# Gathering V rows by token groups, and summing them with 128x32 matmuls in four column strips

## The edit

The rows of `v` are gathered in another order: one gather now holds all 16 picks of eight tokens (8 x 16 = 128 rows), where it held one pick of 128 tokens. For this the expert numbers of a head are spread by a mask (`numbered`) and turned by a small matmul with a constant (`turn_numbers`), copied by ScalarE (`take_turned`), and copied once more by GpSimd as the list of the `v` gathers. The weights are spread the same way by one 128x512 matmul (`spread_ps`), copied to SBUF by ScalarE, and used as sixteen 128x32 operands: gather n adds into the 32 PSUM partitions of its strip (n % 4), so four gathers in a row go to four strips of the array. The 128x128 diagonals go away, and so does the share of the last head's sum that VectorE took. The constants are made by VectorE ahead of the second normalization.

```diff
@@ -234,9 +233,14 @@
         norm2 = T1[:, 1024:2048]
         zeros = T2[:, 1024:1536]
         unread = v3(MODS, 2, D)
-        diag = v3(SM, PK, P)
+        mask8, group8 = gqk[:, 0:8], gqk[:, 16:32]
+        spread, place, ei_v = AI[:, 4096:4608], AI[:, 4608:5120], AI[:, 5120:5632]
+        weighted = T2[:, 1792:1920]
+        numbered = [T2[:, 1920:2048], onorm[:, :]]
         next_products = aw[:, 3 * PK:4 * PK]
         sums = PS[:, BANKS:BANKS + 2, :]
+        spread_ps, turned_ps = PS[:, 0, :], PS[:, 1, 0:PK]
+        COLUMNS = [4 * (n % 4) + n // 4 for n in range(PK)]
...
@@ -451,42 +458,61 @@
 
 
                 pool.tensor_copy(now, ei[:, bass.ds(head * PK, PK)]).then_inc(idx_set, 1)
-                pool.wait_ge(idx_set, head + 1)
+                pool.wait_ge(idx_set, 2 * head + 1)
                 return now
 
-            def gather(src, k, now, slot, arrived):
+            def take_turned(head, parity):
+                now = idx_now[:, (2 + parity) * PK:(3 + parity) * PK]
+                pool.wait_ge(turned_ready, head + 1)
+                pool.sem_inc(slot_free, 1)
+                pool.tensor_copy(now, ei_v[:, bass.ds(head * PK, PK)]).then_inc(idx_set, 1)
+                pool.wait_ge(idx_set, 2 * head + 2)
+                return now
+
+            def gather(src, col, slot, arrived):
                 pool.sem_inc(slot_free, 1)
                 pool.indirect_dma_start(
                     rows[:, slot, :], None, src[0],
-                    bass.IndirectOffsetOnAxis(ap=now[:, k:k + 1], axis=0)).then_inc(arrived[slot], 16)
+                    bass.IndirectOffsetOnAxis(ap=col, axis=0)).then_inc(arrived[slot], 16)
 
             def gather_head(head, parity):
                 now = take_numbers(head, parity)
-
-                for src, used, n in ((peer_u, v_used, 1 - PK), (peer_v, u_used, 1)):
-                    for k in range(PK):
-
-                        pool.wait_ge(used, PK * head + k + n)
-                        gather(src, k, now, k, row_in)
-
-
...
+                for k in range(PK):
+                    pool.wait_ge(v_used, PK * head + k + 1 - PK)
+                    gather(peer_u, now[:, k:k + 1], k, row_in)
+                now = take_turned(head, parity)
+                for n, g in enumerate(COLUMNS):
+                    pool.wait_ge(u_used, PK * head + n + 1)
+                    gather(peer_v, now[:, g:g + 1], n, row_in)
+
+
+            now = take_numbers(0, 0)
             pool.wait_ge(filled, fills[("qry", 7)] + 1)
             for n in range(2 * PK):
                 if n == PK:
-                    numbers.append(take_numbers(1, 1))
+                    now = idx_now[:, PK:2 * PK]
+                    pool.wait_ge(route_step, 2 * ROUTE_STEPS)
+                    pool.tensor_copy(now, ei[:, PK:2 * PK]).then_inc(idx_set, 1)
+                    pool.wait_ge(idx_set, 2)
                 if n >= EARLY:
                     pool.wait_ge(u_used, n - EARLY + 1)
-                gather(peer_u, n % PK, numbers[n // PK], n % EARLY, early_in)
+                gather(peer_u, now[:, n % PK:n % PK + 1], n % EARLY, early_in)
 
             for n in range(2 * PK):
+                if n % PK == 0:
+                    head = n // PK
+                    now = idx_now[:, (2 + head) * PK:(3 + head) * PK]
+                    pool.wait_ge(turned_ready, head + 1)
+                    pool.tensor_copy(now, ei_v[:, head * PK:(head + 1) * PK]).then_inc(idx_set, 1)
+                    pool.wait_ge(idx_set, 3 + head)
                 if n < EARLY:
                     pool.wait_ge(u_used, 2 * PK - EARLY + n + 1)
                 elif n == EARLY:
                     pool.wait_ge(filled, fills[("qry", 15)] + 1)
                 elif n >= PK:
                     pool.wait_ge(v_used, n - PK + 1)
-                gather(peer_v, n % PK, numbers[n // PK], n % PK, row_in)
+                g = COLUMNS[n % PK]
+                gather(peer_v, now[:, g:g + 1], n % PK, row_in)
             with pool.Fori(1, NB * PH // 2) as i:
                 for u in range(2):
@@ -706,21 +732,24 @@
                                      ps[:, 0:2, :], ACT.Copy)
                 nc.scalar.activation(AI[:, 0:4096].rearrange("p (b j n) -> p b j n", b=2, j=16)[:, :, j, :],
                                      ps[:, 2:4, :], ACT.Copy).then_inc(act_read, 1)
+            def take_turned(i):
+
+                act.wait_ge(turned_done, i + 1)
+                act.sem_inc(turn_seen, 1)
+                nc.scalar.activation(ei_v[:, bass.ds(i * PK, PK)], turned_ps, ACT.Copy).then_inc(turned_ready, 1)
+
             def weigh(i, more, products=aw[:, 0:PK]):
 
                 act.wait_ge(u_used, i * PK + PK)
                 nc.scalar.activation(aw[:, PK:2 * PK], products, ACT.Gelu).then_inc(gelu_ready, 1)
-                act.wait_ge(weights_set, i + 1)
-                for k in range(PK):
-
-
-                    if products is next_products:
-                        act.wait_ge(v_used, k + 1)
-                    nc.scalar.activation(diag[:, k, :], ident[:, :], ACT.Copy,
-                                         scale=aw[:, 2 * PK + k:2 * PK + k + 1]).then_inc(diag_ready, 1)
+                act.wait_ge(spread_done, i + 1)
+                nc.scalar.activation(spread, spread_ps, ACT.Copy).then_inc(spread_ready, 1)
                 if more:
                     gates_exp(i + (1 + AHEAD))
-
+                    take_turned(i + AHEAD)
+
+            for i in range(AHEAD):
+                take_turned(i)
             weigh(0, True)
             weigh(1, True, next_products)
@@ -930,16 +959,32 @@
 
             pe.wait_ge(const, 8)
 
-            def add_head(i, arrived, ks=PK, ends=False):
-
-                for k in range(ks):
-                    pe.wait_ge(row_in[k], arrived)
-                    pe.wait_ge(diag_ready, i * PK + (k + 1))
+            def turn_numbers(i, source=numbered[0]):
+                pe.wait_ge(route_step, i * ROUTE_STEPS + ROUTE_STEPS)
+                nc.tensor.matmul(turned_ps, source, group8[:, :], start=True, stop=True).then_inc(turned_done, 1)
+
+            def add_head(i, arrived, ends=False):
+
+                pe.wait_ge(weights_set, i + 1)
+                nc.tensor.matmul(spread_ps, weighted, place, start=True, stop=True).then_inc(spread_done, 1)
+                for n0 in range(0, PK, 4):
+                    for n in range(n0, n0 + 4):
+                        pe.wait_ge(row_in[n], arrived)
+                    if n0 == 0:
+                        pe.wait_ge(spread_ready, i + 1)
                     for h in range(2):
-                        last = nc.tensor.matmul(sums[:, h, :], diag[:, k, :], rows[:, k, 512 * h:512 * h + 512],
-                                                start=False, stop=ends and k == ks - 1)
-                    last.then_inc(v_used, 1)
-
+                        for n in range(n0, n0 + 4):
+                            g, q = COLUMNS[n], slice(32 * (n % 4), 32 * (n % 4) + 32)
+                            last = nc.tensor.matmul(sums[q, h, :], spread[:, 32 * g:32 * g + 32],
+                                                    rows[:, n, 512 * h:512 * h + 512],
+                                                    start=False, stop=ends and n0 == PK - 4)
+                            if h == 1:
+                                last.then_inc(v_used, 1)
+
+            fill_read(pe, ("sc", 15))
+            turn_numbers(0)
+            pe.wait_ge(turned_ready, 1)
+            turn_numbers(1, numbered[1])
 
 
             for b in range(NB):
@@ -949,13 +994,19 @@
                     nc.tensor.matmul(sums[:, h, :], zeros[:, 0:P], zeros[:, :], start=True, stop=False)
                 if b == 0:
                     add_head(0, 16)
-                with pe.Fori(max(1, PH * b), min(PH * (b + 1), NB * PH - 1)) as i:
-                    add_head(i, i * 32)
+                    turn_numbers(AHEAD)
                 if b + 1 < NB:
+                    with pe.Fori(max(1, PH * b), PH * (b + 1)) as i:
+                        add_head(i, i * 32)
+                        turn_numbers(i + AHEAD)
                     for h in range(2):
                         last = nc.tensor.matmul(sums[:, h, :], zeros[:, 0:P], zeros[:, :], start=False, stop=True)
                     last.then_inc(summed, 1)
-            add_head(NB * PH - 1, (NB * PH - 1) * 32, PK - SHARED, ends=True)
+            with pe.Fori(PH * (NB - 1), NB * PH - AHEAD) as i:
+                add_head(i, i * 32)
+                turn_numbers(i + AHEAD)
+            for i in range(NB * PH - AHEAD, NB * PH):
+                add_head(i, i * 32, ends=i == NB * PH - 1)
 
         @block.vector
@@ -1193,6 +1244,13 @@
                 take(V.tensor_tensor(m2[:, j, :], m2[:, j, :], ready(("yb_wb", j)), ALU.mult))
                 fill_read(dve, ("yb_wb", j))
                 V.tensor_tensor(m1[:, j, :], m1[:, j, :], m2[:, j, :], ALU.add).then_inc(m_ready, 1)
+            step(V.memset(place, 0.0))
```

(72 more changed lines are left out.)

## The program it belongs to

```python
def peer_ffn(h, wq, subkeys, u, vtab):
    ...
    top_s, pos = lax.top_k(cand, PEER_TOPK)
    eidx = jnp.take_along_axis(cidx, pos, axis=-1)
    gates = jax.nn.softmax(top_s, axis=-1).astype(h.dtype)
    ...
        a = jax.nn.gelu(jnp.einsum('td,thkd->thk', xb, u[eb]), approximate=False)
        return jnp.einsum('thk,thkd->td', gb * a, vtab[eb])
```

## The kernel as it stood

| | before |
|---|---|
| time, median of 3 runs (lowest to highest) | 2119.78 us (2119.23 to 2120.98) |
| span of the profiled execution | 2132.2 us |
| PE busy | 1650.8 us, 77% |
| DVE (VectorE) busy | 1280.8 us, 60% |
| POOL (GpSimd) busy | 1093.8 us, 51% |
| ACT (ScalarE) busy | 424.5 us, 20% |
| sum matmuls with diagonals (L939) | 946.1 us busy in 2032 records of 629 ns |
| dot products (L1298) | 621.9 us busy, 512 of 1225 ns |
| `u` gathers, issue on POOL (L459) | 543.2 us, 512 of 1061 ns, 5.9 us from issue to landing |
| `v` gathers, issue on POOL (L459) | 532.9 us, 512 of 1041 ns, 6.4 us from issue to landing |

### Profiler output for the unedited kernel

How to read it: one execution, slowest core, us unless ns; L and a number is a source line. 1 busy time by engine, 2 the same in 40 slices (tenths; PEclk the granted TensorE clock), 3 DMA queues, 4 the chain that set the end, 5 groups by cost and what they waited for, 6 DMA issues and landing times.

```text
span 2132.2 us, 19546 instructions
## 1 busy us (share of the span) xinstructions
PE 1650.8 (77%) x4256; PEld 774.1 (36%) x4256; DVE 1280.8 (60%) x2916; ACT 424.5 (20%) x990; POOL 1093.8 (51%) x1077
## 2 busy tenths in 40 slices
PE   5999899999999995777656776567775676856676
PEld 2544654544455542333222332223332232322232
DVE  5124568561325666767586767657677676777645
ACT  2122332222021221211112111112111211112110
POOL 0000000000002767777677777777777777777775
PEclk9999989789999998888877888788888787987888
DMA  9124422103222999999999999999999999999998
GB/s 348 50 79 158 158 80 92 66 0 119 109 79 83 332 345 364 386 388 388 402 321 369 395 388 383 380 361 340 391 389 383 378 407 339 385 380 382 346 395 317
DMA packets 172896, 610.56 MB, mean 286 GB/s; under 512 B 22449, under 2 KB 22577, under 8 KB 172849
## 3 DMA queue, kind: packets, MB, share of 16 engines
q0 software_dynamic: 147456, 536.94, 66.4%
q1 hardware_dynamic: 25394, 73.08, 9.1%
HBM read 607.85 MB, written 2.10 MB: 286 GB/s over the span
## 4 chain that ended last, share of the span: by engine, by line
PE 63%; issue 12%; DMA 9%; DVE 8%; POOL 4%; ACT 2%; SPq 0%; POOLq 0%; DVEq 0%; ACTq 0%
PE PS L939 35%; PE PS L747 22%; DMA WR<-in_peer_u,idx_now 8%; POOL WR L459 4%; DVE MODS L1298 3%; PE PS L903 3%; PE PS L753 1%; DVE VG L1157 1%; DVE selw L1156 1%; DMA XR<-in_x 1%; PE PS L927 1%; ACT SM L719 1%; DVE VG L1148 0%; DVE aw L1298 0%; PE PS L771 0%
## 5 line engine op out<-in xcount | busy, mean ns | idle before, releaser
L939 PE MATMUL PS<-WR,SM 128*128 128x512 f32 x2032 | 946.1, 629 | 419.5 <-ACT SM L719 410.8
L1298 DVE CUSTOM_DVE_ANT_0 MODS<-WR,HT 128x1024 f32<-128x1024 f32 x512 | 621.9, 1225 | 237.0 <-DMA WR<-in_peer_u,idx_now 223.7
L939 PEld LDWEIGHTS PS<-WR,SM 128*128 128x128 f32 x2032 | 408.9, 203 | 957.5 <-issue 512.4
L459 POOL DMA_INDIRECT WR<-in_peer_u,idx_now x512 | 543.2, 1061 | 195.3 <-issue 125.6
L459 POOL DMA_INDIRECT WR<-in_peer_v,idx_now x512 | 532.9, 1041 | 172.4 <-issue 144.7
L747 PE MATMUL PS<-HT,WR 128*128 128x512 f32 x464 | 207.3, 607 | 0.0
L712 ACT ACTIVATE aw<-aw 128x16 f32<-128x16 f32 x32 | 6.9, 216 | 991.6 <-DVE aw L1298 991.6
L719 ACT ACTIVATE SM<-ident,aw 128x128 f32<-128x128 f32 x512 | 153.6, 387 | 23.4 <-DVE aw L1304 15.7
L747 PEld LDWEIGHTS PS<-HT,WR 128*128 128x128 f32 x464 | 89.9, 196 | 111.6 <-issue 111.4
L422 POOL MEMSET SM<- 128x512 f32 x1 | 0.5, 524 | 227.9 <-PE PS L753 227.9
L747 PE MATMUL PS<-FQ,WR 128*128 128x512 f32 x256 | 112.6, 593 | 0.0
(11 more groups left out here) (207 smaller groups left out, 1241.9 us busy)
## 6 DMA issues: line engine op xcount, KB each, us to landing
WR<-in_w_in SPq DMA_DIRECT2D x4, 4096.0 KB, 12.9
WR<-in_w_ada SPq DMA_DIRECT2D x4, 4096.0 KB, 13.3
WR<-in_w_ada SPq DMA_DIRECT2D x4, 2048.0 KB, 13.4
WR<-in_peer_wq SPq DMA_DIRECT2D x2, 4096.0 KB, 15.0
WR<-in_peer_u,idx_now POOLq DMA_INDIRECT x512, 5.9
WR<-in_peer_v,idx_now POOLq DMA_INDIRECT x512, 6.4
WR<-in_w_out SPq DMA_DIRECT2D x1, 4096.0 KB, 12.8
WR<-in_w_in SPq DMA_DIRECT2D x1, 3072.0 KB, 13.2
```

The source lines that it names most:

```text
L459: pool.indirect_dma_start(rows[:, slot, :], None, src[0], bass.IndirectOffsetOnAxis(ap=now[:, k:k + 1], axis=0)).then_inc(arrived[slot], 16)
L939: last = nc.tensor.matmul(sums[:, h, :], diag[:, k, :], rows[:, k, 512 * h:512 * h + 512], start=False, stop=ends and k == ks - 1)
L1298: V.tensor_tensor_reduce(unread[:, k % 2, :], rows[:, slot, :], h2[:, b, :], 1.0, 0.0, ALU.mult, ALU.add, products[:, k:k + 1]).then_inc(u ...
```

## Forecast, written ahead of the run

The prediction took GpSimd's gather issue to bound the steady part, with the transfer engines full; 2119.8 + 24 (second list) + 13 (late start) - 15 (turns) - 2 (tail), about 2140, shaded to 2137 us, range 2107 to 2154.

## On the chip

The kernel now needs 0.97% more time.

The changed kernel took 2143.66 us (median of 4 runs, 2135.81 to 2148.19) where the kernel before took 2120.05; the ratio is 1.0097, with a 95% interval of 1.0073 to 1.0122. It is about 21 us slower by the ratio, 24 us by the two medians: one per cent, and clear of the interval. Timed again in a later group of runs its ratio was 1.0104 (1.0052 to 1.0157).

The account below looks back on a forecast made before the run.

Parts of the forecast that it names:

- GpSimd's issue is the limit, TensorE has time to spare: From about 740 us on, GpSimd issues gathers almost without a break; TensorE idles in each 43 us head, so cheaper sums don't shorten it.
- The rival, that the transfers (share 0.99) set the pace: Transfers set the pace, the second list is absorbed, turns give back 9 us each: about 2106 us; chance of faster 0.25.
- The second list costs 24 us: On GpSimd's path, each head fetches a second list: 0.79 us more, times 30 heads, 24 us.
- The late start costs 13 us: First eight V gathers, out at 727.38 us before, wait until about 743; eight gathers and three us of delay, +13 us.
- The turns and the tail give back 17 us: Faster sums remove GpSimd's idle time and slower issue at three block turns, -15 us; the tail gains about 2 us.
- The spread product and its copy are hidden: Ahead of each head's sums, the spread product and 128x512 copy add some 3 us, hidden behind TensorE's idle time.
- The shading to 2137: Whole kernel: the sum of about 2140 us lowered to 2137, as the transfer queue may absorb part of the copies.
- The unshaded sum, 2140: Whole kernel: 2119.8 + 24 + 13 - 15 - 2, about 2140 us.

Follow-up runs that it names:

- the cheaper sums alone: Changed kernel without GpSimd's second list from the third head on, first eight V gathers not waiting for the turned list: 2104.64 us, 0.9935 of the kernel before.

## Looking back

### Why the prediction was right

The main cause: GpSimd, which issues the gathers, sets the pace of the last two thirds of the kernel, and the change gave it one more list of numbers to fetch in each of 30 heads. With the V rows fetched in the old order in both, the changed kernel took 2142.19 us with that list and 2116.29 us without it, 25.9 us less; putting only such a list into the kernel before raised it from 2125.14 to 2147.54 us (ratio 1.0115, +24 us). The second cause is a late start: the first V gathers now need a list that TensorE and ScalarE can make only after the last query product. Letting eight of them go ahead took the ratio from about 1.010 to 1.0029. Against both stands the gain of cheaper sums: without the list and with the eight gathers ahead, the kernel took 0.9935 of the time before, 14 us less (below: the cheaper sums alone).

Point by point:

- *GpSimd's issue is the limit, TensorE has time to spare.* Held in the steady part: the median time from head to head is 43.8 us before and 43.9 us with the cheaper sums alone. TensorE's busy time fell by 490 us and bought 14, though the chain that ended last lay to 63% on TensorE in the profile before. What made the judgement possible was that GpSimd's busy 228 us in 300 together with the fixed 0.30 us between gathers nearly fills the stretch. The rival, that the transfers (share 0.99) set the pace, fell: their share was 0.98 to 0.99 at 374 to 376 GB/s with the list and 1.00 at 383 to 384 without it.
- *The second list costs 24 us.* Measured 25.9 us, but its parts were other than said, so part of the agreement is luck. A list was priced at 0.79 us from the one that stands before the U gathers. The new one stands among the dot products, its copy takes 0.52 instead of 0.21 us, and so it takes 1.11 us. That would be 33 us for 30 heads. Between the traces with and without the list the gathers' own time sums to 960.4 and 966.1 us, 6 us of it back; over the 30 heads 0.86 us each is left. Put into the kernel before, the same list took 35 us of GpSimd's time and cost 24, as it also used up GpSimd's waits at the block turns.
- *The late start costs 13 us.* Ten of it were for eight gathers and three for a later restart. The eight gathers are worth 9.8 us in the traces (the third head's list comes 118.1 us behind the first one, and 108.3 us when they go ahead) and 12 to 16 us in the times. The restart did come 3 us later, V gathers at 743.04 us where the kernel before resumed at 740.20. Against the kernel before, 9.4 us are left at the third head's list, as eight gathers there had waited 0.48 us more each for the slow diagonals, 4 us in all. The prediction didn't name these waits.
- *The turns and the tail give back 17 us.* The cheaper sums alone gave 14. GpSimd's waits at the turns, 4.69, 4.15 and 2.92 us, are gone, 11 us beyond the fixed gap. But they were gone as well where only the second list was added and the diagonals stayed, since a later GpSimd no longer meets unfinished sums: in the changed kernel either part of the change would have removed them. Where the prediction also let the slow issue at the turns shrink, it missed: VectorE still runs a block's first dot products back to back, and while it does, a gather takes up to 1.99 us, before and after. What it left out is the start of the sums, where another eleven gathers behind the third head's list waited 0.78 instead of 0.30 us for the diagonals, 5 us. From the last V gather to the end it was 16.3 us before and 14.0 us after, the 2 us said for the tail; a second profile of the changed kernel has 15.8.
- *The spread product and its copy are hidden.* Held: of the 298.9 us that TensorE idled ahead of the sums, 298.1 ended with a V row's arrival. In one head of the changed kernel's trace (ScalarE's copy, then the first sums):

```profile
1535.30 0.60 ACT L746 ACTIVATE AI<-PS 128x512 f32<-128x512 f32 x1 [2.82 <-PE PS L969]
1538.18 3.70 PE L978 MATMUL PS<-WR,AI 128*32 128x512 f32 x16 [2.91 <-DMA WR<-in_peer_v,idx_now]
```

- *The shading to 2137.* It allowed for the transfer queue absorbing part of the list. The unshaded sum, 2140, was nearer to the 2143.66 measured. The three measured terms, 26, 10 to 15 and -14, make 22 to 27 us, beside the 21 to 24 us of the whole; each is uncertain by about 5 us or more, so nothing further can be read from that.

### What to carry to other kernels

Before making an engine cheaper, add up the issuing engine's busy time and its fixed gaps: where they fill the stretch, only that engine's instructions count, and here a copy of 16 numbers with its wait cost nearly as much as a gather (1.11 and 1.24 us). Price an added instruction at the place where it will stand and not by its twin elsewhere. If a new dependency moves the first transfer of a long, paced stream, the delay arrives at the end: 9.8 us at the third head were 12 to 16 us in the time, equal within the noise. Before setting two traces side by side, count both from the same event: two of these traces stood 3.4 us apart before the first gather.

### What was not expected of the hardware

Gathers and dot products run in lock step. In the changed kernel's first turn, with the dot products of VectorE (L1363) back to back:

```profile
1070.05 1.22 DVE L1363 CUSTOM_DVE_ANT_0 MODS<-WR,HT 128x1024 f32<-128x1024 f32 x1
1070.09 1.99 POOL L474 DMA_INDIRECT WR<-in_peer_u,idx_now  x1 [0.30 <-issue]
...
1072.34 1.22 DVE L1363 CUSTOM_DVE_ANT_0 MODS<-WR,HT 128x1024 f32<-128x1024 f32 x1
1072.38 1.98 POOL L474 DMA_INDIRECT WR<-in_peer_u,idx_now  x1 [0.30 <-issue]
...
1074.63 1.22 DVE L1363 CUSTOM_DVE_ANT_0 MODS<-WR,HT 128x1024 f32<-128x1024 f32 x1
1074.67 1.99 POOL L474 DMA_INDIRECT WR<-in_peer_u,idx_now  x1 [0.31 <-issue]
```

A gather's issue takes 1.99 us instead of 0.94, and the next one starts 2.29 us later, which is two dot products (one starts every 1.145 us). With small gaps between the dot products, as in the steady part, it is mostly 0.94 to 1.1 us. A copy of 16 numbers on GpSimd grows likewise among them, from 206 to 513 ns (medians) in the kernel before with a second list. The Trainium skill ("SBUF — State Buffer", SBUF: two separate sides) describes an exclusive lock between VectorE instructions with two SBUF inputs and GpSimd instructions that read SBUF. The trace's lock step fits it, but no run here took the dot products away to prove it. What the transfers show is delayed: they were still at 386 GB/s, share 0.99, from 1070 to 1080 us while GpSimd issued a gather every 2.29 us, and fell to 239 GB/s only in the next 10 us. A gather of 512 KB every 2.29 us is 229 GB/s, so before that they must have lived on gathers issued earlier. A busy share near 1 in the transfers therefore doesn't say that the transfers set the pace.
